# Attention scores in four quadrants of TensorE, with smaller first pieces, a scaled fold and a tail in halves, on eight cores

## The chip, the cores and the metric

The kernel runs on all 8 cores of one Trainium2 chip. Each core computes 64 of the 512 tokens to the end. The metric is the device time of the slowest core in microseconds.

## What is computed

One layer of a hybrid decoder trunk: 512 tokens, width 1024, 256 memory tokens, float32 throughout. Cut to what matters here:

```python
h = x + 0.5 * swiglu(rms(x), ffn1)                    # hidden width 2816
n = rms(h); proj = n @ w_in                           # a, g (conv), q, k, v
u = silu(layer_norm(depthwise_conv31(a * sigmoid(g))))
q, k = rope(q), rope(k)                               # 4 heads, two halves of 64 each
p1 = softmax(causal(q1 @ k1.T / 8)); p2 = softmax(causal(q2 @ k2.T / 8))
o = rms((p1 - lam * p2) @ v)
h = h + concat(u, o) @ w_out
h = h + memory_cross_attention(rms(h), rms(mem))      # w_xq, w_xkv, w_xo
h = h + 0.5 * swiglu(rms(h), ffn2)
y = rms(h)
```

## The kernel before

**Tiling.** Keys and values need all earlier tokens, so each core computes the first SwiGLU and the projections k and v for all 512 tokens; everything behind that is done for its own 64 tokens. The weights come in tiles of 1 MB (128 x 2048 float32), in the order of `PLAN`: `gu1` and `down1` interleaved, then `conv_g`, `conv_a`, `q` twice in halves, `k`, `k`, `v`, `v`, then 20 tiles of `out`, `xq`, `xk`, `xv`, `xo` (4 each), 22 of `gu2` and 11 of `down2`. SyncE issues all loads in this order (`load(n)`, L440); a load waits until the tile that held its buffer is used (`w_used`), or until the memory it reuses is free (`scores_done`, `max_done`, `xs_done`).

**Split products.** For the tiles of all tokens (`gu1`, `down1`, `k`, `v`) ScalarE writes a rounded copy `w_hi` (`hi_part`, L474), VectorE the rest `w_lo` (`low_part`, L838), and TensorE makes three fast products for each (`product`, L1233 to L1235). The activations are split alike into `n_hi` and `n_lo`. The first two tiles and x come in four pieces of two chunks (128 rows of the contraction) each, `FIRST = 4`; `first_hi` and `first_lo` (L1196) split the pieces. 28 matmuls on ones (`keep_busy(WARM_UP, 7)`, L1353) run ahead of the first product. GpSimd adds the squares of x (`add_square`), which `token_sums` sums over partitions and `spread` distributes.

**Own tokens.** The products of the 64 own tokens are full float32 and have the weights as the moving operand: `own_product` (L1240) puts chunk c in the column half c % 2 of the array, so neighbouring chunks use different halves. The two half sums in `rows` are then added and turned by `fold_rows` (through `halved`, L1251 and L1252) into `folded_out`.

**Scores.** `turn_query` writes a head's two query halves into `qd` and `qs` as blocks of a 128 x 128 matrix whose other blocks are zeros, set by GpSimd. `scores(h)` is two float32 matmuls of 128 x 128 by 512 (L1298, L1299). Rows 0 to 63 of a bank are then the first half's scores and rows 64 to 127 the second's. The order is: sum of the convolution (bank 6), scores of heads 0 and 1 (banks 4, 5), sum of squares of the layer norm (bank 7), head 2 (bank 6), the wait for `ln_copied`, and head 3 (bank 7). VectorE's `maximum(h)` (L898) masks and takes the maximum, ScalarE's `exps(h)` the exponentials, `fold_weights(h)` the weight 1/sum or -lam/sum through the column `sign`, which `fold_probs` applies.

**Scaling.** Behind `out` and `xo`, `add_own` (L944) adds the four folded chunks into `h_own`, and `own_gain` (L952) then multiplies them by the norm's gain into `op_b` or `op_a`, which the next tiles read.

**Tail.** The last tile's rows are copied at once (`copy_rows`, L509), folded, added, squared, summed, rooted, inverted, and `y` (L1191) is stored by one DMA (L466).

Of the kernel before, what the change touches and what calls it, by code (L numbers as in the profile page):

```python
# [29 lines left out]
P = 128  # L30
# [14 lines left out]
HD = 64  # L45
# [47 lines left out]

MIXED_BANK = (4, 5, 6, 7, 0, 1, 2, 3)
# [17 lines left out]
WARM_UP = 28  # L112
FIRST = 4

PIECES = 2 * FIRST - 1
# [66 lines left out]
ISSUED = [[n + 2] if n + 2 < AT["conv_g", 0] else [] for n in range(N_TILES)]  # L182

# [12 lines left out]
def hybrid_layer(nc, xT, memT, mem, positions, columns, constants, weights, out):  # L196
    base = (nc.sbuf_base + 63) // 64 * 64

    with ExitStack() as ctx:
# [96 lines left out]
        eps, lam_exp, sign = small[:, 0:1], small[:, 1:3], small[:, 3:4]  # L296
        da_gain, r_col = small[:, 4:5], small[:, 8:12]
# [8 lines left out]
        w_first = [[sem(f"w_first{n}_{p}") for p in range(FIRST - 1)] for n in range(2)]  # L306
        w_hi_act, w_lo_dve, w_used = sem("w_hi_act"), sem("w_lo_dve"), sem("w_used")
        x_landed = [sem(f"x_landed{c}") for c in range(FIRST)]
# [7 lines left out]
        chunk_squared = sem("chunk_squared")  # L316
# [17 lines left out]
        o_sq_done, o_stat, o_std, o_scaled = map(sem, ("o_sq_done", "o_stat", "o_std", "o_scaled"))  # L334
        own_added, own_gained, own_sq, own_parts, own_stat, own_std = map(sem, (
# [11 lines left out]
        y_done = sem("y_done")  # L347
# [44 lines left out]
        def first_piece(p):  # L392

            return slice(p * TILE // FIRST, (p + 1) * TILE // FIRST)

        def piece_landed(n, p):

            return w_first[n][p] if p < FIRST - 1 else w_landed[n]
# [11 lines left out]
        def _(sp):  # L410
# [31 lines left out]
            def load_piece(n, p):  # L442
                cols = first_piece(p)
                sp.dma_start(w_raw[n][:, cols], weights[n][:, cols]).then_inc(piece_landed(n, p), 16)
# [3 lines left out]
            for p in range(FIRST):  # L448

                sp.dma_start(hT[:, 2 * p:2 * p + 2, :], x_view[:, 2 * p:2 * p + 2, :]).then_inc(x_landed[p], 16)  # L450
                load_piece(0, p)
            for p in range(FIRST):
                load_piece(1, p)
# [11 lines left out]
            sp.wait_ge(y_done, 1)  # L465
            sp.dma_start(out.rearrange("(c p) t -> p c t", p=P), y[:, :, :]).then_inc(y_stored, 16)  # L466
            sp.wait_ge(y_stored, 16)

        @block.scalar
        def _(act):  # L470
# [107 lines left out]
            def ffn2_step(step, n):  # L578

                if step % 2 == 0:  # L580
                    half = step // 2
                    if 0 <= half - 1 < UNITS_2 and half % 2 == 1:
                        copy_rows("gu2", half - 1, n - 1)
# [6 lines left out]
            def after(kind, i, n):  # L590
# [48 lines left out]
                elif kind == "v" and i == 1:  # L639
# [21 lines left out]
                    o_square(0)  # L661
                    o_square(1)
                    o_root(0)
# [18 lines left out]
                elif kind == "xk":  # L682
                    if i == 0:
                        act.wait_ge(mem_spread, 1)
                        act.activation(mem_r[:, :], bank[:, 3, 0:M], ACT.Copy).then_inc(mem_r_copied, 1)
                    copy_rows("xk", 2 * i, n)
                    if i in (1, 2):
                        xk_copy(i - 1)
                    if i == 3:

                        load_table(ACT.Exp)
                        x_exps(0)
                        xk_copy(2)
# [24 lines left out]
                elif kind == "down2":  # L718
# [9 lines left out]
            def first_hi(n, p):  # L728
                cols = first_piece(p)
# [7 lines left out]
            for p in range(FIRST):  # L737
                act.wait_ge(x_landed[p], 16)
                for c in (2 * p, 2 * p + 1):
                    gained_hi(c, G_FFN1)  # L740
                first_hi(0, p)
            for p in range(FIRST):
                first_hi(1, p)
                for c in (2 * p, 2 * p + 1):
# [8 lines left out]
        def _(pool):  # L753
            pool.memset(ones[:, :], 1.0).then_inc(consts_set, 1)
            pool.memset(eps, EPS).then_inc(consts_set, 1)
            pool.memset(qd[:, :, :], 0.0).then_inc(consts_set, 1)
            pool.memset(qs[:, :, :], 0.0).then_inc(consts_set, 1)
            pool.memset(sign[0:HD, :], 1.0).then_inc(sign_set, 1)
# [9 lines left out]
            def add_square(phase, chunk):  # L768
                if phase == 0:
                    pool.wait_ge(x_landed[chunk // 2], 16)  # L770
# [62 lines left out]
        def _(dve):  # L833
# [42 lines left out]
            def turn_query():  # L876
# [11 lines left out]
                dve.wait_ge(consts_set, 4)  # L888
# [12 lines left out]
            def fold_weights(h):  # L901
# [3 lines left out]
                step(dve.tensor_tensor(weight[:, h:h + 1], inverse[:, h:h + 1], sign, ALU.mult))  # L905
# [33 lines left out]
            def add_own(phase, b, factor):  # L939
                c0, unit = 4 * b, (("out", "xo", "down2")[phase], b)  # L940
                dve.wait_ge(folded, UNIT[unit] + 1)
                if phase == 0:
# [762 lines left out]
```

## Time and profile before

| | us |
|---|---|
| three runs | 592.33, 593.5, 622.65 |
| median | 593.5 |
| the profiled execution, its own time | 591.45 |
| its span, slowest core (core 7) | 589.7 |
| spans of the other cores | 587.0 to 589.6 |

The span runs from a core's first instruction to its last; the profiled execution's own time holds 1.75 us more than the longest span. All views below are of core 7 unless they say otherwise. A float32 matmul leaves two records in the trace, one for each of its halves; a product of the split form leaves one.

### The profile page before, as it was taken

To read this page: it belongs to the slowest core of one execution; us is meant where nothing else is said; L and a number is where in the kernel's file an instruction comes from. 1 tells how busy PE (TensorE), PEld (TensorE's weight loads), DVE (VectorE), ACT (ScalarE), POOL (GpSimd) and SP (SyncE) were. 2 spreads that over 40 slices of the span, in tenths; PEclk is the share of its full clock that TensorE was granted. 3 is DMA by queue.
4 is the path that set the end of the run, shared out by engine and by line. 5 is a ranking of instruction groups with operands and counts; after the bars stand their busy time and mean duration, and the time that the engine had idled before them with its cause. 6 is when DMAs were issued, how large, how long until landed. Compare 5 with 4: busy or idle time off the path is not lost.

```text
span 589.7 us, 7645 instructions; the slowest of 8 cores (587.0 to 589.7 us)
## 1 busy us (share of the span) xinstructions
PE 575.6 (98%) x3290; PEld 425.9 (72%) x3290; DVE 269.6 (46%) x348; ACT 172.7 (29%) x236; POOL 115.3 (20%) x71
## 2 busy tenths in 40 slices
PE   8999999999999999999999999999999998999995
PEld 8777888888888888888888888647867357644442
DVE  2647665454353454344444534982942433132212
ACT  3734422232222312222213311761035323122120
POOL 1599997000000000000000000527800000000000
PEclk9999999999999999999999999999999999999999
DMA  7997132231231221322211312695469999999991
GB/s 195 329 321 260 72 144 71 78 137 71 83 131 72 103 111 71 123 92 73 71 72 71 143 71 81 226 303 183 140 215 342 323 342 345 347 334 326 334 345 46
DMA packets 18596, 106.14 MB, mean 180 GB/s; under 512 B 2817, under 2 KB 3969, under 8 KB 6658
## 3 DMA queue, kind: packets, MB, share of 16 engines
q1 hardware_dynamic: 18560, 105.65, 52.5%
q8 instruction: 26, 0.43, 0.3%
q14 instruction: 8, 0.07, 0.0%
q10 hardware_dynamic: 2, 0.00, 0.0%
HBM read 105.38 MB, written 0.26 MB: 179 GB/s over the span
## 4 chain that ended last, share of the span: by engine, by line
PE 88%; DVE 6%; DMA 2%; ACT 2%; issue 1%; SPq 0%; DVEq 0%; ACTq 0%
PE bank L1233 22%; PE bank L1235 22%; PE bank L1234 22%; PE bank L1240 15%; PE bank L1251 5%; DMA hT<-in_xT 2%; DVE n_lo L854 2%; DVE w_lo L838 2%; PE bank L1252 1%; PE bank L1298 1%; PE bank L1299 1%; DVE hT L1056 1%; PE bank L1294 0%; ACT w_hi L474 0%; DVE o_r L850 0%
## 5 line engine op out<-in xcount | busy, mean ns | idle before, releaser
L1233 PE MATMUL bank<-n_hi,w_hi 128*128 128x512 f32 x384 | 151.0, 393 | 2.7 <-DVE w_lo L1196 2.0
L1235 PE MATMUL bank<-n_hi,w_lo 128*128 128x512 f32 x384 | 149.5, 389 | 0.0
L1234 PE MATMUL bank<-n_lo,w_hi 128*128 128x512 f32 x384 | 149.5, 389 | 0.0
L838 DVE TENSOR_TENSOR w_lo<-w_raw,w_hi 128x2048 fp32r<-128x2048 f32 (+1 forms) x36 | 85.8, 2387 | 34.3 <-ACT w_hi L474 34.3
L474 ACT ACTIVATE w_hi<-w_raw 128x2048 fp32r<-128x2048 f32 (+1 forms) x36 | 66.7, 1858 | 70.8 <-PE bank L1235 68.1
L1233 PEld LDWEIGHTS bank<-n_hi,w_hi 128*128 128x128 f32 x384 | 72.1, 188 | 19.8 <-issue 2.1
L1235 PEld LDWEIGHTS bank<-n_hi,w_lo 128*128 128x128 f32 x384 | 72.1, 188 | 15.2
L1234 PEld LDWEIGHTS bank<-n_lo,w_hi 128*128 128x128 f32 x384 | 72.1, 188 | 15.0 <-issue 0.2
L1233 PE MATMUL bank<-h_hi,w_hi 128*128 128x512 f32 x176 | 68.5, 389 | 0.0
L1234 PE MATMUL bank<-h_lo,w_hi 128*128 128x512 f32 x176 | 68.5, 389 | 0.0
L1235 PE MATMUL bank<-h_hi,w_lo 128*128 128x512 f32 x176 | 68.5, 389 | 0.0
L1240 PE MATMUL bank<-w_raw,op_a 128*64 128x512 f32 x240 | 55.6, 593 | 0.8 <-DVE op_a L952 0.4
L778 POOL COPY ss<-gate 128x512 f32<-128x512 f32 x1 | 0.6, 611 | 268.8 <-ACT gate L494 268.8
L1033 DVE TENSOR_TENSOR up<-bank,r_bc 128x512 f32<-128x512 f32 x22 | 15.2, 689 | 74.5 <-PE bank L1235 74.5
L1056 DVE SCALAR_TENSOR_TENSOR hT<-bank,hT 128x512 f32<-128x512 f32 x48 | 31.9, 685 | 28.6 <-PE bank L1235 28.6
L602 ACT ACTIVATE h_hi<-hf 128x512 fp32r<-128x512 f32 x22 | 13.9, 632 | 93.5 <-DVE hf L1036 93.5
L1234 PEld LDWEIGHTS bank<-h_lo,w_hi 128*128 128x128 f32 x176 | 33.0, 188 | 6.9
L1235 PEld LDWEIGHTS bank<-h_hi,w_lo 128*128 128x128 f32 x176 | 33.0, 188 | 6.9
L1233 PEld LDWEIGHTS bank<-h_hi,w_hi 128*128 128x128 f32 x176 | 33.0, 188 | 6.8
L600 ACT ACTIVATE gate<-gate 128x512 f32<-128x512 f32 x22 | 13.9, 632 | 74.5 <-DVE gate L1031 74.5
L1240 PEld LDWEIGHTS bank<-w_raw,op_a 128*64 128x64 f32 x240 | 17.9, 137 | 23.9 <-issue 23.8
L830 POOL TENSOR_TENSOR taps_x<-u_win,par 128x992 f32<-128x992 f32 x8 | 24.7, 3126 | 17.6 <-ACT u_win L633 14.8
(214 smaller groups left out, 664.8 us busy)
## 6 DMA issues: line engine op xcount, KB each, us to landing
w_raw<-in_weights SPq DMA_DIRECT2D x93, 1024.0 KB, 14.7
hT<-in_xT SPq DMA_DIRECT2D x4, 512.0 KB, 9.5
w_raw<-in_weights SPq DMA_DIRECT2D x8, 256.0 KB, 11.8
memT_raw<-in_memT SPq DMA_DIRECT2D x1, 1024.0 KB, 24.7
w_raw<-in_weights SPq DMA_DIRECT2D x2, 512.0 KB, 3.8
mem_raw<-in_mem SPq DMA_DIRECT2D x1, 1024.0 KB, 10.7
const<-in_constants SPq DMA_DIRECT2D x1, 416.5 KB, 14.3
out_yT<-y SPq DMA_DIRECT2D x1, 256.0 KB, 2.6
```

Of the source, the lines that this page charges most:

```text
L474: act.activation(w_hi[HI_SLOT[n]][:, 0:w], w_raw[RAW_SLOT[n]][:, 0:w], ACT.Copy).then_inc(w_hi_act, 1)
L600: act.activation(gate[:, i % 2, :], gate[:, i % 2, :], ACT.Silu).then_inc(silu_done, 1)
L602: act.activation(h_hi[:, i % H_SLOTS, :], hf[:, i % 2, :], ACT.Copy).then_inc(h_hi_done, 1)
L830: pool.tensor_tensor(taps_x[m % len(taps_x)][:, :, :], windows, taps, ALU.mult).then_inc(taps_done, 1)
L838: dve.tensor_tensor(w_lo[s][:, 0:w], w_raw[s][:, 0:w], w_hi[HI_SLOT[n]][:, 0:w].bitcast(F32), ALU.subtract).then_inc(w_lo_dve, 1)
L1033: dve.tensor_tensor(up[:, b, :], bank[:, gu1_banks(i)[1], :], r_bc[:, :], ALU.mult).then_inc(up_scaled, 1)
L1056: dve.scalar_tensor_tensor(out=hT[:, c, :], in0=bank[:, 4 + j, :], scalar=0.5, in1=hT[:, c, :], op0=ALU.mult, op1=ALU.add).then_inc(hT_rea ...
L1233: pe.matmul(dst, w[0], x[0], start=first, stop=False)
L1234: pe.matmul(dst, w[0], x[1], start=False, stop=False)
L1235: return pe.matmul(dst, w[1], x[0], start=False, stop=last)
L1240: return pe.matmul(dst[half, :], x, w, start=c < 2, stop=c >= count - 2)
L1251: pe.matmul(dst[0:OWN, :], w[:, 0:OWN], x, start=start, stop=stop)
```

## The change

- Scores: `pair_scores(g)` computes heads 2g and 2g+1 together. Each 128 x 128 matmul with its zero blocks becomes two of 64 x 64, so each pair and operand (`qd`, `qs`) has four matmuls, one for each quadrant of the array: row half a, column half (a + h) % 2. The odd head's halves come out in swapped rows, so `sign` has a column for even and one for odd heads. The zeros of `qd` and `qs` are no longer set. The sum of squares stands between the two pairs, the wait for `ln_copied` ahead of the second, and VectorE copies `ln_r` right behind `maximum(0)`.
- First tile: x and tile 0 in five pieces (chunks 0, 1, 2-3, 4-5, 6-7), tile 1 in four; 22 matmuls on ones for 28. Both splits of tile 3 are issued with those of tile 2. The last three squares are added on VectorE, and GpSimd adds that sum once.
- Later sums: `token_sums(1, 3)` stands between the second and third matmul of the second `conv_a` tile instead of ahead of the tile; `spread(1, 3)` stands behind the second `q` tile instead of ahead of it. The sums of the attention's norm come for each pair of heads apart.
- Scaling at the fold: `own_gain_ahead` multiplies the old `h_own` by the gain early; `own_gain_chunks` adds folded chunk times gain to that, chunk by chunk, ahead of `add_own`; TensorE waits per chunk. The first four `gu2` tiles are ordered so that both second halves follow both first halves (`GU2`).
- Cross attention: the table load of the exponential ahead of the copy, `x_maximum(0)` ahead of `copy_rows`, `xk_copy(2)` ahead of `x_exps(0)`.
- Tail: copy, fold, add and squares of the last four chunks in two halves, with a bank each; `y` computed and stored in two halves.

```diff
+GU2 = [(0, 0), (1, 0), (0, 1), (1, 1)] + [divmod(i, 2) for i in range(4, FC)]
+LAST_FOLD = (5, 6)
-WARM_UP = 28
-FIRST = 4
-PIECES = 2 * FIRST - 1
+WARM_UP = 22
+CUTS = ((0, 1, 2, 4, 6, DC), (0, 2, 4, 6, DC))
+PIECES = len(CUTS[0]) + len(CUTS[1]) - 3
+ISSUED[0:2] = [[2, 3], []]
...
-            def scores(h):
-                pe.wait_ge(k_turned, 2 * h + 2)
-                pe.matmul(bank[:, 4 + h, :], qd[:, h, :], k_cos[:, h, :], start=True, stop=False)
-                pe.matmul(bank[:, 4 + h, :], qs[:, h, :], k_sin[:, h, :], start=False, stop=True).then_inc(scores_done, 1)
+            def pair_scores(g):
+
+                pe.wait_ge(k_turned, 4 * g + 4)
+                for q, k in ((qd, k_cos), (qs, k_sin)):
+                    for h in (2 * g, 2 * g + 1):
+                        for a in range(2):
+                            part, to = slice(a * HD, (a + 1) * HD), (a + h) % 2 * HD
+                            last = pe.matmul(bank[to:to + HD, 4 + h, :], q[part, h, a * OWN:(a + 1) * OWN], k[part, h, :],
+                                             start=k is k_cos, stop=k is k_sin)
+                        if k is k_sin:
+                            last.then_inc(scores_done, 1)
...
                         pe.wait_ge(q_done, 4)
-                        scores(0)
-                        scores(1)
+                        pair_scores(0)
                         pe.wait_ge(ln_sq_done, 1)
                         sum_over_partitions(bank[:, 7, 0:OWN],
                                             [ln_sq[:, c * OWN:(c + 1) * OWN] for c in range(CC)]).then_inc(ln_sums, 1)
-                        scores(2)
                         pe.wait_ge(ln_copied, 1)
-                        scores(3)
+                        pair_scores(1)
...
                     maximum(0)
+                    dve.wait_ge(ln_sums, 2)
+                    dve.tensor_copy(ln_r[:, :], bank[:, 7, 0:OWN]).then_inc(ln_copied, 1)
                     maximum(1)
                     fold_weights(0)
-                    dve.wait_ge(ln_sums, 2)
-                    dve.tensor_copy(ln_r[:, :], bank[:, 7, 0:OWN]).then_inc(ln_copied, 1)
...
+            def own_gain_chunks(phase, b):
+
+                dst, g, unit = (op_b, op_a)[phase], (G_XATTN, G_FFN2)[phase], (("out", "xo")[phase], b)
+                dve.wait_ge(folded, UNIT[unit] + 1)
+                dve.wait_ge(gained_ahead, phase + 1)
+                for k in range(4):
+                    c = 4 * b + k
+                    dve.scalar_tensor_tensor(out=dst[:, c, :], in0=folded_out(unit)[:, k, :],
+                                             scalar=par[:, g + c:g + c + 1], in1=dst[:, c, :], op0=ALU.mult,
+                                             op1=ALU.add).then_inc(own_gained, 1)
...
                 elif kind == "xq":
                     if i == 0:
+                        own_gain_chunks(0, 1)
                         add_own(0, 1, 1.0)
                         own_reduce(0, 0)
                         own_reduce(0, 1)
...
                 elif kind == "conv_a":
-                    last_tokens(n, i, 2)
-                    if i:
+                    last_tokens(n, i, 2, (lambda: token_sums(1, 3)) if i else None)
+                elif kind == "k":
+                    if i == 0:
                         pe.wait_ge(const_landed, 16)
                         pe.wait_ge(col_std, 2)
                         spread(1, 3)
-                elif kind == "k":
...
-                        copy_rows("down2", 1, n)
-                        own_square(2, 1)
+                        act.wait_ge(w_used, n + 1)
+                        act.wait_ge(folded, UNIT["down2", 1] - 1)
+                        for t in range(2):
+                            cols = slice(2 * t * P, 2 * (t + 1) * P)
+                            act.activation(rows[:, 1, cols], bank[:, rows_bank(("down2", 1)), cols],
+                                           ACT.Copy).then_inc(last_rows, 1)
...
+            for b in range(2):
+                sp.wait_ge(y_done, b + 1)
+                sp.dma_start(y_view[:, 4 * b:4 * b + 4, :], y[:, 4 * b:4 * b + 4, :]).then_inc(y_stored, 16)
+            sp.wait_ge(y_stored, 32)
```

## Rows read from the trace of the kernel before

**Rows 1.** The page: busy us of each engine, share of the span, instructions.

```profile
PE 575.6 (98%) x3290; PEld 425.9 (72%) x3290; DVE 269.6 (46%) x348; ACT 172.7 (29%) x236; POOL 115.3 (20%) x71
```

**Rows 2.** Spans and granted TensorE clock of the cores, the slowest.

```profile
core 7: 589.7 us, clock 0.998
```

**Rows 3.** TensorE's waits: us in total, times, longest us.

```profile
PE bank L1233 <- DVE w_lo L1196: 2.0, 2, 1.3
PE bank L1251 <- DVE xfold L988: 1.2, 1, 1.2
...
PE bank L1233 <- DVE w_lo L838: 0.7, 1, 0.7
PE bank L1294 <- DVE sq L865: 0.7, 1, 0.7
PE bank L1240 <- DVE op_a L952: 0.4, 2, 0.2
PE bank L1240 <- DVE op_a L927: 0.4, 1, 0.4
...
PE bank L1240 <- DVE op_b L952: 0.2, 1, 0.2
```

**Rows 4.** Stretches: PE, PEld, DVE, ACT, POOL busy, clock, DMA share, GB/s.

```profile
432.00:436.00 4.00, 4.00 (x25) 1.98 (x24) 1.18 (x3) 2.04 (x3) 0.00 (x0) 1.00 0.29 106
454.00:500.00 46.00, 43.34 (x541) 26.02 (x542) 16.35 (x39) 13.49 (x32) 0.00 (x0) 1.00 1.00 342
576.00:580.00 4.00, 4.00 (x22) 1.42 (x20) 0.00 (x0) 0.00 (x0) 0.00 (x0) 1.00 0.07 27
```

**Rows 5.** The last weight load: ns in the queue, start, time from start to landing.

```profile
L440 SPq DMA_DIRECT2D w_raw<-in_weights x1: 3767/3767/3767, 543.6 to 543.6; - x1
...
DMA to landing us min/median/max: 34.8/34.8/34.8
```

**Rows 6.** The chain that ended last: the last products (start us, us, records).

```profile
574.00 7.75 PE bank L1240 x36
```

**Rows 7.** Timeline of the first 20 us: TensorE, then ScalarE.

```profile
1.02 9.46 PE L1353 MATMUL bank<-ones 128*128 128x128 f32 x56 [1.02 <-POOL small L755]
...
18.22 0.47 PE L1233 MATMUL bank<-n_hi,w_hi 128*128 128x512 f32 x1 [1.33 <-DVE w_lo L1196]
...
15.30 1.34 ACT L484 ACTIVATE n_hi<-hT,par 128x512 fp32r<-128x512 f32 x2 [2.27 <-DMA hT<-in_xT]
```

**Rows 8.** Core 5: TensorE's first product, and a stretch behind it (columns as rows 4).

```profile
11.64 0.47 PE L1233 MATMUL bank<-n_hi,w_hi 128*128 128x512 f32 x1 [2.13 <-DVE w_lo L1196]
...
12.00:15.00 3.00, 3.00 (x9) 2.33 (x8) 2.28 (x4) 2.85 (x5) 0.00 (x0) 0.50 1.06 402
```

**Rows 9.** Timeline of TensorE: the second `q` tile.

```profile
395.02 1.94 PE L1240 MATMUL bank<-w_raw,n_own 128*64 128x512 f32 x8
```

**Rows 10.** The scores: the chain that ended last (two rows), then VectorE's timeline.

```profile
433.85 0.86 PE bank L1299 x2
...
439.81 0.86 PE bank L1299 x2
...
434.87 0.70 DVE L898 CUSTOM_DVE_ANT_0 bank<-bank,const 128x512 f32<-128x512 f32 x1 [1.60 <-PE bank L1299]
...
437.64 0.22 DVE L1110 COPY ln_r<-bank 128x64 f32<-128x64 f32 x1
```

**Rows 11.** Timeline of `xq`: ScalarE behind the landing of `mem_raw`, TensorE's sum.

```profile
465.35 1.06 ACT L546 ACTIVATE mem_sqs<-mem_raw 128x1024 f32<-128x1024 f32 x1
...
469.35 0.22 PE L1251 MATMUL bank<-sq_parts,ones 128*64 128x64 f32 x1
```

**Rows 12.** The tail: ScalarE's copy, the store's issue, its time to landing.

```profile
581.77 0.60 ACT L509 ACTIVATE rows<-bank 128x512 f32<-128x512 f32 x1 [6.85 <-PE bank L1240]
...
586.67 0.40 SPq L466 DMA_DIRECT2D out_yT<-y  x1
...
out_yT<-y SPq DMA_DIRECT2D x1, 256.0 KB, 2.6
```

More of the change, by code:

```diff
@@ L768, in add_square @@
             def add_square(phase, chunk):
+                if phase == 0 and chunk >= DC - 3:
+                    if chunk == DC - 1:
+                        pool.wait_ge(late_squares, 2)
+                        pool.wait_ge(ss_done, DC - 3)
+                        pool.tensor_tensor(ss[:, :], ss[:, :], square_of(0, DC - 2), ALU.add).then_inc(ss_done, 3)
+                    return
                 if phase == 0:
-                    pool.wait_ge(x_landed[chunk // 2], 16)
+                    pool.wait_ge(x_landed[0], 16)
                 else:
@@ L1199, in _ @@
             dve.wait_ge(par_landed, 16)
-            for p in range(FIRST):
-                for c in (2 * p, 2 * p + 1):
+            for p in range(len(CUTS[0]) - 1):
+                for c in chunks_of(0, p):
                     gained_lo(c, G_FFN1, c + 1)
@@ L1259, in fold_rows, with own_tile @@
                 last.then_inc(folded, 1)
[L1261 removed]
+            def own_tile(n, unit, half, x, between=None, gained_before=None):
                 for k in range(4):
@@ L1595, in use @@
                     if i == FC // 2 - 1:
-                        fold_rows("down2", 1)
-                        pe.wait_ge(own_parts, 5)
-                        pe.wait_ge(own_sq, 6)
-                        sum_over_partitions(bank[:, 0, 0:OWN], [sq_parts[:, 0, :]] + [squares[:, c, :] for c in range(4, DC)]
-                                            ).then_inc(own_stat, 1)
+                        for t in range(2):
+                            pe.wait_ge(last_rows, t + 1)
+                            for c in (2 * t, 2 * t + 1):
+                                last = halved(bank[:, LAST_FOLD[t], c * OWN:(c + 1) * OWN],
+                                              rows[:, 1, c * P:(c + 1) * P], fold_1, True, True)
+                            last.then_inc(last_folded, 1)
+                        pe.wait_ge(own_parts, 5)
+                        halved(bank[:, 0, 0:OWN], ones, sq_parts[:, 0, :], True, False)
+                        for c in range(4, DC):
+                            if c % 2 == 0:
+                                pe.wait_ge(own_sq, 6 + (c - 4) // 2)
+                            last = halved(bank[:, 0, 0:OWN], ones, squares[:, c, :], False, c == DC - 1)
+                        last.then_inc(own_stat, 1)
             pe.wait_ge(consts_set, 2)
```

169 lines of the change are left out of this document (100 added, 69 removed).

## Prediction

> **What bounds the kernel now.** I read the page's busy shares first, then the spans of the cores, TensorE's waits, a table of stretches, and the loads at the end. TensorE is busy 98% of the span [rows 1], and its waits sum to a few microseconds [rows 3]. That says "TensorE-bound", and up to the value projection it is. The table of stretches says something else of the last quarter. In 432 to 436 us the DMA engines are 29% busy; in 454 to 500 us they are 100% busy at 342 GB/s; only in 576 to 580 us do they fall to 7% [rows 4]. So from the second half of the projections the weights are one unbroken stream. TensorE uses a tile in 1.72 us (36 records, 8 to a tile, in 7.75 us [rows 6]), where 1 MB at 342 GB/s takes 3.07 us. It lives off tiles that landed ahead, and that stock shrinks to the end. How far? The last load starts at 543.6 and lands 34.8 us later, at 578.4 [rows 5]. The last products end at 581.75, so the last tile is begun at 581.75 - 1.72 = 580.03 [rows 6]. The **slack of the last tile is 1.6 us**, that of the one before some 1.3 us more (3.07 - 1.72). TensorE may come 1.6 us earlier against the stream before it waits for weights.
>
> So the change has three kinds of gains. What comes ahead of 432 us moves the stream too, as its last burst of loads is released by the first `v` tile, used there. What comes between 432 and 580 us counts up to 1.6 us. What is behind the last tile counts in full.
>
> **Ahead of the stream.**
> *First tile.* Warm-up: 56 records in 9.46 us [rows 7], 0.17 us each on average. Six matmuls less are 12 records, 2.0 us at the average; the last ones are quicker than the first, and I take 1.3, an estimate. On core 7 that buys nothing. TensorE's last stall there ends at 18.22, behind chunks 4 and 5 of x, which ScalarE gets at 15.30 [rows 7]. These bytes stand behind the same bytes in the new order, and the piece of chunks 4 and 5 has its old size. TensorE would reach them 1.3 us sooner and wait 1.3 us longer. Cores whose data come in time gain the 1.3, but the slowest core sets the metric. Two more DMA issues ahead of the rest (0.4 us each, by the store's issue [rows 12]) are hidden as long as the bytes queue behind each other, as they seem to when x lands only at 15.30; else they cost 0.8. Taken: 0; bounds -1.7 (below) to +1.3.
> *Squares.* The last three now cost GpSimd one addition for three, and VectorE two, in a stretch where it waits for the first matmul of the positions. TensorE does not wait for GpSimd's sums on core 7: among its waits [rows 3] there is none for them. Taken: 0.
> *Tile 3.* Its split is issued ahead of the normalisation's steps, and TensorE's wait of 0.7 us for `w_lo` L838 goes [rows 3]. Next late is the diagonal of `token_norm(0)`, now queued on VectorE behind a second `low_part`. I expect it just in time. Taken: 0.7; bounds -0.7 to 0.7.
> *Later sums.* TensorE's wait of 0.7 us for `sq` L865 [rows 3] goes, as the second `q` tile (1.72 us of work, shown with its pipeline's end as 1.94 [rows 9]) now stands ahead of `spread`. The sums come two matmuls later, but VectorE is busy with three `low_part` until then and is the later one. The key's tables wait for `spread`, which comes 1 us later against the `k` products; the first is needed behind 24 of them. Taken: 0.7; bounds 0.3 to 0.7.
> Sum: **1.4 us**, for TensorE and for the stream.
>
> **Within the stream.**
> *Scores.* One 128 x 128 matmul takes 0.86 us [rows 10]; there are eight. The trace has no matmuls in two row halves at once. Nearest are the column halves: a pair of chunks is four records in 7.75 / 9 = 0.86 us [rows 6], so two halves cost no more than one full one. If four quadrants do the same, the eight become four steps of 0.86, 3.44 us less. If none overlap they are sixteen, 6.9 us more. I take the overlap, as the nearest row has it. Of the 3.44 the wait for `ln_copied` keeps some. The first pair ends where head 0 ended before, at 433.85 + 0.86 = 434.71; `maximum(0)` still starts at 434.87 and ends some 0.75 later; the copy of `ln_r`, 0.22 long, moves from 437.64 to right behind it [rows 10]. The second pair starts at 436.0, where before TensorE worked on head 2, and ends at 437.8 instead of 440.67 [rows 10]: 2.85 us. What is late next, `fold_probs(0)`, has the first `v` block of twelve products ahead of it. The wait for `ln_copied` has the whole second pair and the `v` tile queued behind it; VectorE has only `maximum(0)` ahead of the copy.
> *Sums of heads apart, scaling by chunks.* The waits L927 (0.4), `op_b` L952 (0.2) and `op_a` L952 (0.4) go [rows 3]: 1.0 us. Four small operations stand for one, but TensorE follows chunk by chunk.
> *A new wait.* ScalarE's squares of `mem_raw` start at 465.35, with its landing, and stand ahead of `own_square(0, 1)` [rows 11]. `mem_raw` belongs to the stream and moves by 1.4 only, to 463.95; 1.06 us of squares [rows 11] and some 1.2 for the read of their sum, `own_square` and a reduction (estimate) bring the sum to 466.2. TensorE's sum at 469.35 [rows 11] would move by 1.4 + 2.85 + 0.6, to 464.5, and must wait 1.7.
> *Cross attention.* The 1.2 us for `xfold` L988 [rows 3] loses its table load and a copy: 1.0.
> Sum: 2.85 + 1.0 - 1.7 + 1.0 = 3.15 us. The slack lets 1.6 through; TensorE then waits for the last two tiles, 0.8 us each. Taken: **1.6**; bounds 0 to 3.
>
> A page speaks against the quadrants: in the Trainium skill, "TensorEngine Tiling (Array Packing)", Restrictions and Gotchas, different row tiles cannot access one PSUM bank at the same time. Both quadrants of a head do so here, in different partitions. By that page a step would be two of 0.86 and the scores would be as long as before, or 0.4 longer with the wait for `ln_copied`. By my sum TensorE would still be some 1.6 us early at the last tile, and the end would be the same.
>
> **Tail.** From 581.77 (copy) to the store's issue at 586.67 is 4.9 us [rows 12]. In halves the copy's first part is out 0.2 earlier, fold, addition and squares overlap, and `y` in halves lets the first store go early: I work the second issue out at 4.15 us behind the last product, 0.75 less. The landing of 256 KB took 2.6 us [rows 12]; half of it perhaps 0.25 less. Taken: **1.0**; bounds 0.2 (more instructions, two landings) to 1.5.
>
> **Sum.** 1.4 + 1.6 + 1.0 = 4.0 us: 591.45 becomes 587.45. The median shown, 593.5, is 2.05 above the profiled execution, the lowest run 0.9 above. I add 1.55, between them: **589.0**.
>
> **Rivals.**
> *The stream does not hold.* If the stock at the end is larger, or the stream faster, the whole 3.15 counts, and 4.85 without the new wait: 5.55 to 7.25 us, 585.8 to 587.5. For it: most cores have shorter spans, and their streams may end sooner. Against: core 7 is the slowest [rows 2], and its last landing leaves 1.6 us [rows 5, 6].
> *Early gains fail.* A core that waits long for its first data also loses its clock. Core 5 stood idle 2.13 us ahead of its first product, and in 12 to 15 us its granted clock was 0.50 [rows 8], the 1.2 GHz level, which cost half of the 3 us and a little more behind them, 1.7 us. On core 7 the stall grows from 0.7 to 2.0 us with the shorter warm-up. There the next stall absorbs it; on a core without one, 1.7 is lost and only the rest remains: 2.3 us, 590.7.
> *The quadrants do not overlap: slower.* Place: the scores. Price: sixteen times 0.86 for eight, 6.9 us. TensorE comes at the last tile 6.9 - 1.4 - 2.0 = 3.5 us later than before, behind its landing; less 1.0 at the tail, 2.5 us slower: 595.5. It decides from the point where the scores cost 4.4 us more than before. For it: no row has row halves at once. Against: column halves overlap fully.
> *The quadrants save nothing* but do no harm: gains as in the forecast within 0.5 us, 589.3.
>
> **How the numbers follow.** Forecast, with the last rival in it (the end is the same): 0.6. The stream does not hold: 0.15. Early gains fail: 0.18. Slower: 0.07. The forecast's own bounds reach 3 us either way with all terms at their ends; with the cases of 0.15 and 0.18 the range is 585.2 to 593.0. A gain of over 2%, about what a measurement of this kernel can tell from no change, would be 11.9 us, nearly all idle time of TensorE; a loss of it needs more than the slower rival. Faster 0.02, same 0.96, slower 0.02.
>
> **What would show it.** In the profile after: the scores in 5 to 5.5 us with the wait for `ln_copied` in it, of about 0.8 us behind `ln_r`; no waits for `sq` L865, `w_lo` L838 and the gains; a wait of 1 to 2 us at the sum in `xq`; the DMA share at 1.00 until about 575, the last landing near 577, and behind the cross attention TensorE's first waits for a DMA, under 2 us, at the last two tiles. Wrong it would be if those are missing and the last tile is begun much ahead of 578 us, if the last landing does not move with the first `v` tile, or if a granted clock under 1.00 shows in the head.

## The result, and the profile after

The changed kernel takes **589.5 us** (median of 7 runs, 588.65 to 590.43) against 593.5 for the kernel before: ratio 0.9945, interval 0.9927 to 0.9962. The ratio goes by five of the seven executions of the kernel before, whose mean is 592.8; it makes the gain 3.3 us, clear of 1 by its interval, and well under 2%. The forecast was 589.0. The profiled execution went from 591.45 to 588.65 us, 2.8 less where the sum had 4.0.

In some executions, of both kernels and in the experiments below, part or all of the chip was granted a clock of 0.81 to 0.97 and the time was longer (622.65 and 669.79 us of the kernel before are taken for such and left out of the ratio), so times at the full clock are told from the cores with 0.985 or more.

The page of the changed kernel, to set beside [rows 1]:

```profile
PE 571.9 (97%) x3294; PEld 419.9 (72%) x3294; DVE 276.6 (47%) x368; ACT 173.3 (30%) x239; POOL 111.2 (19%) x67
```

and the span of its slowest core, now core 4, beside [rows 2]:

```profile
core 4: 586.9 us, clock 0.996
```

TensorE has 3.7 us less to do, and the span is 2.8 shorter: some idle time has come back. Its waits on core 4 (us in total, times, longest us):

```profile
PE bank L1302 <- DVE w_lo L1260: 3.2, 2, 2.9
PE bank L1320 <- DVE sq_parts L1001: 2.6, 1, 2.6
PE bank L1309 <- DMA w_raw<-in_weights: 1.6, 3, 0.7
...
PE bank L1376 <- DVE ln_r L1152: 0.4, 1, 0.4
```

Against [rows 3]: the waits for `xfold`, the third tile's `w_lo`, `sq`, `op_a` and `op_b` are gone. In their place stand two new ones, the sum in `xq` (2.6) and the landing of weights (1.6), and the stall in the first tile has grown from 2.0 to 3.2.

**The scores.** The chain of core 4 (start us, us, records), to set beside [rows 10]:

```profile
431.50 1.95 PE bank L1376 x16
433.53 0.70 DVE bank L923
...
434.43 1.95 PE bank L1376 x16
```

Eight matmuls of 64 x 64, 512 columns, take 1.95 us, where four of 128 x 128 took 3.44. Both pairs take 4.88 us from first to last.

**The end of the stream.** TensorE's timeline (start us, us, line, tiles, records, idle time before):

```profile
572.96 1.94 PE L1309 MATMUL bank<-w_raw,hid 128*64 128x512 f32 x8 [0.35 <-DMA w_raw<-in_weights]
575.63 1.94 PE L1309 MATMUL bank<-w_raw,hid 128*64 128x512 f32 x8 [0.74 <-DMA w_raw<-in_weights]
578.09 1.94 PE L1309 MATMUL bank<-w_raw,hid 128*64 128x512 f32 x8 [0.51 <-DMA w_raw<-in_weights]
```

The last load and the tail, from the chain (start us, us):

```profile
543.36 34.68 DMA w_raw<-in_weights
...
580.07 0.39 ACT rows L740
...
583.40 0.42 DVE y L1254
```

The last tile lands at 543.36 + 34.68 = 578.04 and is begun at once. Before, it landed at 578.4 [rows 5] and was begun 1.6 us later. The slack is used up. Core 7 had the least of it: from the last landings and copies, the other cores of the kernel before had 1.9 to 3.5 us, and the mean of all eight was 2.6. From the copy to the end of the span is 586.9 - 580.07 = 6.8 us, on all eight cores 6.75 to 6.83; before it was 589.7 - 581.77 = 7.9 [rows 2, 12].

**The sum in `xq`.** ScalarE, then TensorE (columns as above), beside [rows 11]:

```profile
464.99 1.06 ACT L558 ACTIVATE mem_sqs<-mem_raw 128x1024 f32<-128x1024 f32 x1 [2.97 <-DMA mem_raw<-in_mem]
...
466.05 0.40 ACT L549 ACTIVATE squares<-h_own 128x256 f32<-128x256 f32 x1
...
467.13 0.27 PE L1320 MATMUL bank<-sq_parts,ones 128*64 128x64 f32 x1 [2.58 <-DVE sq_parts L1001]
```

`mem_raw` comes only 0.36 us earlier than on core 7 before, and the own square stands behind its squares. In the mean of the eight cores ScalarE starts on it 1.6 us earlier (464.1 before, 462.5 after), and the wait is 0.2 to 2.6 us, 1.6 in the mean.

**The head.** TensorE's timeline of core 4, to set beside [rows 7]:

```profile
14.56 0.47 PE L1302 MATMUL bank<-n_hi,w_hi 128*128 128x512 f32 x1 [2.91 <-DVE w_lo L1260]
...
15.10 0.40 PE L1304 MATMUL bank<-n_hi,w_lo 128*128 128x512 f32 x1
...
17.08 0.63 PE L1304 MATMUL bank<-n_hi,w_lo 128*128 128x512 f32 x1
17.50 0.63 PE L1302 MATMUL bank<-n_hi,w_hi 128*128 128x512 f32 x1
```

and its stretches (columns as [rows 4]), beside [rows 8]:

```profile
16.00:18.00 2.00, 2.00 (x6) 1.52 (x6) 1.98 (x4) 1.81 (x4) 0.00 (x0) 0.50 1.08 377
18.00:20.00 2.00, 2.00 (x8) 1.58 (x7) 2.00 (x4) 1.98 (x4) 0.00 (x0) 0.70 1.01 303
```

A little over 1 us behind the end of a stall of 2.9 the granted clock falls to 0.50, the 1.2 GHz level. A record then takes 0.63 us for 0.40, and one follows the other in 0.42 us (17.50 - 17.08). Cores 6 and 7 show the same; the other five do not.

**Where the stream's part went.** The first `v` tile is used (seen in the load issued behind it) at 430.92 on core 4, 432.21 on core 7 before: 1.3 earlier, and 1.6 in the mean of eight cores (431.05 to 429.48). `mem_raw` moved by as much in the mean (above). The last landing moved by 0.36 on the slowest core and by 0.2 in the mean (576.3 to 576.1), so 0.9 and 1.4 us are missing at the end of the stream. In this execution the weights flowed slower: 331 to 337 GB/s in 460 to 570 us (mean of the cores 334.4), against 335 to 338 before (336.6). Over 125 us of transfer that is 0.8 us of the 1.4 missing in the mean.

**The span in three parts.** The last copy of the rows starts the tail. From the first `v` tile to that copy the kernel before takes 149.6 us on each of its eight cores, so nothing but the program's own work and waits for other engines, the same on all, sets that stretch. The changed kernel takes 147.2 to 150.6, mean 148.7. The 2.8 us between the slowest cores are 1.3 ahead of the first `v` tile, 0.4 from there to the copy and 1.1 in the tail; in the mean of the cores they are 1.6, 0.9 and 1.2.

### The profile page after: what moved, and what is told of

It reads as the page before. It is cut to its first block, busy times and chain, and to the rows that moved or that the text cites. A ratio compares the mean times of both kernels' runs of the same rounds, so it can differ in the third digit from the quotient of the medians.

```text
span 586.9 us, 7680 instructions; the slowest of 8 cores (581.7 to 586.9 us)
## 1 busy us (share of the span) xinstructions
PE 571.9 (97%) x3294; PEld 419.9 (72%) x3294; DVE 276.6 (47%) x368; ACT 173.3 (30%) x239; POOL 111.2 (19%) x67
## 4 chain that ended last, share of the span: by engine, by line
PE 87%; DMA 10%; ACT 1%; DVE 1%; SPq 0%; issue 0%; DVEq 0%; ACTq 0%
PE bank L1302 23%; PE bank L1304 23%; PE bank L1303 23%; PE bank L1309 9%; DMA w_raw<-in_weights 8%; PE bank L1320 4%; DMA mem_raw<-in_mem 2%; PE bank L1348 2%; PE bank L1321 1%; PE bank L1376 1%; PE bank L1367 0%; PE bank L1361 0%; SPq L460 0%; ACT mem_sqs L558 0%; PE bank L1481 0%
## 5 line engine op out<-in xcount | busy, mean ns | idle before, releaser
L1309 PEld LDWEIGHTS bank<-w_raw,op_a 128*64 128x64 f32 x240 | 16.0, 137 | 24.0 <-issue 23.6
L1320 PEld LDWEIGHTS bank<-const,rows 128*64 128x64 f32 x232 | 16.8, 138 | 15.5 <-issue 8.1
```

The costliest lines, as they stand in the source:

```text
L1309: return pe.matmul(dst[half, :], x, w, start=c < 2, stop=c >= count - 2)
L1320: pe.matmul(dst[0:OWN, :], w[:, 0:OWN], x, start=start, stop=stop)
```

## The experiments

The theory: the end is set by the stream of weights, so whatever TensorE gains behind the first `v` tile is waited away above 1.6 us. The main rival: TensorE's own work still sets the end, and each microsecond counts.

The kernels of one occasion ran beside each other, with the kernel before among them. Occasions 2 and 3 were on different chips, so kernels of different occasions are compared by their distance to the kernel before of each. The changed kernel itself ran in the first measurement and on occasion 2, not beside the kernels of occasion 3 nor beside e1 to e6.

**Pooled cores.** Every execution lists the span of each core. Mean spans of the cores at the full clock (standard error of each 0.1 to 0.4 us, at the least, as the cores of one execution are not independent):

| kernel | occasion | cores | mean span us |
|---|---|---|---|
| changed, first measurement | 1 | 56 | 585.3 |
| before | 2 | 80 | 589.3 |
| changed (a_after) | 2 | 42 | 585.0 |
| old scores (b_old_scores) | 2 | 50 | 585.1 |
| old tail (d_old_tail) | 2 | 38 | 585.6 |
| before | 3 | 56 | 588.6 |
| long warm-up (g_warm28) | 3 | 28 | 582.7 |
| pieces, square first (f_pieces_first) | 3 | 32 | 582.0 |
| half loads, square first (h_short_first) | 3 | 32 | 580.2 |

### The scores

**e1_old_scores, b_old_scores**, the same kernel twice: the changed kernel with the scores of before.

```diff
-                        pair_scores(0)
+                        scores(0)
+                        scores(1)
...
+                        scores(2)
                         pe.wait_ge(ln_copied, 1)
-                        pair_scores(1)
+                        scores(3)
```

> The changed kernel with the scores as they were: 128 x 128 matmuls with zero blocks, eight of 0.86 us; all else of the change stays. Theory (the weight stream sets when the last tiles can be used): TensorE reaches the last tiles about 2.9 us later, most of it is taken from the wait at the sum in xq (2.6 us in the changed kernel) and from the waits for weights at the end, and the end moves by 0 to 0.5 us. Rival (the scores are on the path): 2.9 us slower, a ratio 0.005 worse than the changed kernel.

> The changed kernel with the scores as they were, against the changed kernel on the same chip. Where the granted clock is near 1.00, theory (stream): 0 to 0.5 us later; rival (scores on the path): 2.9 us later. Where the chip grants a lower clock all along, both say 3 us later, as no wait for the stream is left to cover the scores.

The first time the slowest cores were granted 0.91: 629.32 us, before 630.57, without the changed kernel beside it and without a wait for weights or `sq_parts` on any core, so what was expected of it can't be tested. The second: ratio of full-clock runs to the kernel before 0.992 (0.9871 to 0.9968), against 0.9945 for the changed kernel. In the table 585.1 against 585.0. The scores themselves (core 1, chain):

```profile
430.71 1.05 PE bank L1374 x2
431.77 0.86 PE bank L1375 x2
...
437.73 0.86 PE bank L1375 x2
```

They run from 430.71 to 438.59, 7.9 us; the quadrants take 4.88. So **3.0 us of TensorE's time are worth 0.1 us at the end** (standard error 0.3). The rival's 2.9 is out. The one profiled execution of each, on the same occasion, has 147.8 us from the first `v` tile to the last copy for the changed kernel (six cores) and 149.0 for the old scores (four); 1.3 of it stands in the stream, which took 145.6 and 147.0 us to its last landing. One execution each can't tell the 1.2 from 0.1. The waits of the old scores on core 1 show where the 3.0 go in the changed kernel: the wait at the sum in `xq` is missing altogether, that for weights is there.

```profile
PE bank L1305 <- DVE w_lo L1263: 4.4, 3, 2.4
PE bank L1312 <- DMA w_raw<-in_weights: 1.9, 3, 1.0
```

**e6_unswapped**: the two heads of a pair use the same two quadrants instead of all four. (The sign of the odd heads' weight goes with it.)

```diff
-                            part, to = slice(a * HD, (a + 1) * HD), (a + h) % 2 * HD
+                            part, to = slice(a * HD, (a + 1) * HD), a * HD
```

> The changed kernel with both heads of a pair on the same two quadrants: half a always in column half a, so only two of the four quadrants are used and two matmuls of 64 x 64 can run at once. If the overlap is one of quadrants, each pair's scores take 3.8 us instead of 1.95, 3.4 us more in all. If matmuls of 64 rows never overlapped more than two at a time, 1.95 stays. Theory (the weight stream sets the end): the end moves by at most 0.5 us in spite of the 3.4. Rival (scores on the path): 3.4 us slower, a ratio to before of 1.000.

Chain of core 7, whose granted clock was 0.89 in the mean of the span, but 1.00 here, as the stretch below shows (columns as [rows 4]):

```profile
470.11 3.58 PE bank L1376 x16
474.63 3.65 PE bank L1376 x16
...
470.00:474.00 4.00, 4.00 (x32) 1.41 (x30) 1.18 (x3) 1.91 (x3) 0.00 (x0) 1.00 0.56 197
```

The same sixteen records take 3.6 us on two quadrants and 1.95 on four. So all four work at once, and two of them are in two row halves that write one bank, in different partitions. The end: 642.33, before 642.32, ratio 1.0001 (0.9982 to 1.002). That is the number of the rival, 1.000; by the theory the end would have stayed within 0.5 us of the changed kernel's. None of the eight cores has a wait for weights left at this clock, so the case that the theory speaks of, a stream that TensorE waits for, was not there; the changed kernel was not run beside it, and the ratio gives no price of the quadrants. It fits that each microsecond counts where no such wait is left.

**e5_first_short_old**: old scores, the own square first and the half loads (both edits below), beside e6.

> Three edits to the changed kernel: the old scores (eight 128 x 128 matmuls), ScalarE's square of the own columns ahead of the squares of the memory rows, and half of the columns of the last 19 weight tiles not loaded (all products run). Against the same kernel with the quadrants, whose waits for the stream are gone too: theory and rival agree on 2.9 us more here, as nothing is left to cover the scores. Against the kernel before: if the stream is what caps the change, this kernel without the quadrants is still faster than the changed kernel with its full stream, a ratio to before of 0.990 to 0.994.

637.8 us, ratio 0.9918 (0.9897 to 0.9939). It is 4.5 us quicker than e6 with scores about as long, but two edits differ, and the mean granted clock was 0.885 against 0.889. The ratio lies in the expected 0.990 to 0.994, but no core waits for weights here either, so it doesn't show the stream as the cap. I take nothing from it about the scores.

### The stream

**h_short_first**: the last 19 tiles are loaded over half of their columns; the other half keeps what an earlier tile left there. TensorE's work is unchanged. The own square stands first.

```diff
-                sp.dma_start(w_raw[s][:, 0:width(n)], weights[n][:, 0:width(n)]).then_inc(w_landed[s], 16)
+                w = TILE // 2 if n >= AT["gu2", 12] and before is not None else width(n)
+                sp.dma_start(w_raw[s][:, 0:w], weights[n][:, 0:w]).then_inc(w_landed[s], 16)
```

> The changed kernel with the own square ahead of the memory squares, and with the last 19 weight tiles loaded over half of their columns only (the other half of each tile keeps what an earlier tile left there, so this part of the down projection is computed on wrong weights): it frees TensorE from the stream at the end, the arithmetic and its duration unchanged. Theory (the stream takes back what the parts before it give): no DMA waits at the last tiles, and the DMA waits (1.6 to 3.8 us per core) and the 2.6 us at sq_parts come out of the span, 3 to 5 us below the changed kernel: ratio to the kernel before 0.986 to 0.989. Rival (the end is TensorE's own, the DMA waits being only the last of several causes): under 1.5 us below the changed kernel, 0.992 or more.

In each execution some cores ran at the full clock: 580.2 in the mean, 8.4 us below the kernel before on the same occasion; the changed kernel is 4.3 below it on occasion 2. The difference, **4.1 us (standard error 0.4), is what the stream and the wait in `xq` together cost the changed kernel**. No run at the full clock takes only one of the two away. Core 5's waits have neither:

```profile
PE bank L1303 <- DVE w_lo L1261: 3.2, 2, 2.1
PE bank L1433 <- POOL small L777: 1.0, 1, 1.0
PE bank L1321 <- ACT rows L741: 0.5, 1, 0.5
```

From the first `v` tile to the last copy the four cores take 144.1 to 144.3 us, where the kernel before took 149.6: with the stream out of the way TensorE gains 5.4 us in this stretch. The changed kernel took 148.7 in the mean, 4.5 more than h; its two new waits sum to 3.8 in the mean of the cores (2.2 and 1.6). In a_after it took 147.8, 3.7 more.

**e2_short_stream, e4_first_short**: the half loads alone, and with the own square first.

> The changed kernel, with only half of the columns loaded for the last 19 weight tiles (9.5 MB less); all products run, on what the buffers hold. Theory: TensorE's waits for DMA at the last tiles (1.6 us on the slowest core, 2.6 to 3.8 on others) go, and the end comes 1.5 to 3 us sooner, nothing else changes. Rival (TensorE is the bound, these waits are noise of the landing): within 0.5 us of the changed kernel.

> Both: the square ahead, and half of the columns of the last 19 weight tiles not loaded. Theory: now the time saved in xq reaches the end: 3 to 5 us sooner than the changed kernel, 1.5 to 2.5 more than the short stream alone. Rival (the wait in xq was covered by a later one): as the short stream alone.

623.33 and 622.58 us, before 630.57, beside e1. They gain 7 to 8 us on the kernel before, but the mean granted clock of their cores was 0.930, that of the kernel before 0.922, about 5 us of 620 by itself. Between the two lie 0.75 us, where 1.5 to 2.5 were expected. At that clock even whole loads left no wait for weights (e1, e3), so the question can't be put there; h is the same kernel as e4 where it can.

**e3_square_first**: the own square ahead of the memory's squares.

```diff
+                        own_square(0, 1)
                         act.wait_ge(mem_landed, 16)
                         memory_squares(0)
-                        own_square(0, 1)
```

> The changed kernel with ScalarE's square of the own columns ahead of the squares of the memory rows, so that it does not stand behind the landing of mem_raw. Theory: the wait of TensorE at the sum in xq (2.6 us on the slowest core) shrinks to some 1 us, the waits for weights at the last tiles grow by as much, and the end does not move (under 0.4 us). Rival: the end comes 1.5 to 2.6 us sooner.

626.92 us beside e1, 2.4 less than e1. At that clock there was next to nothing to remove: e1 has no wait for weights or `sq_parts`, and e2, with the quadrants and the old order of the squares, has 0.3 to 0.8 us for `sq_parts` on three cores and none on five. So it tells nothing of the order of the squares. That the 3 us of scores count again where the stream has slack would fit the 2.4, but the runs of e1 alone spread by 3 us.

**a_after**: the changed kernel again, beside b and d.

> The changed kernel once more, beside the others of this call. Theory: as measured, a ratio to before of 0.993 to 0.996 where the granted clock is near 1.00. If the chip grants a lower clock all along, TensorE falls behind the stream, no wait for weights is left at the end, and the ratio tells the path of TensorE alone: scores 3 us, waits 2 us, tail 1 us, some 0.990 to 0.994. Rival (TensorE bound in both): the same ratio at either clock.

One of its eight runs had all cores at the full clock, 589.91 us, too few for a ratio; the cores at the full clock are in the table. Core 1, the slowest of those at the full clock (585.7):

```profile
PE bank L1302 <- DVE w_lo L1260: 2.8, 1, 2.8
PE bank L1320 <- DVE sq_parts L1001: 2.5, 1, 2.5
PE bank L1309 <- DMA w_raw<-in_weights: 1.6, 2, 1.1
```

The same three waits. Its stream flowed at 336.2 GB/s (six cores), as the kernel before's, and from the first `v` tile to the last landing it took 144.8 to 146.9 us on these six, 145.6 in the mean, before 145.3. So the longer stream in the first profile (146.6) belongs to that execution, not to the change: here the last landing comes at 574.9 in the mean, 1.4 earlier than before, and the gain ahead of the stream did reach its end.

### The head

**g_warm28**: the old warm-up.

```diff
-WARM_UP = 22
+WARM_UP = 28
```

> The changed kernel with the old warm-up, 28 matmuls instead of 22. Theory (the shorter warm-up widens the stall behind the first product until TensorE's clock falls): the stall ahead of the second chunk's product is about 1 to 1.3 us shorter than with 22 on the same core, and the granted clock stays at 1.00 between 12 and 20 us on the cores where the changed kernel showed 0.50 for about 3 us. What that buys ahead of the stream is 0 to 1 us at the first v tile, and as the stream sets the end, under 0.5 us in the span. Rival (the clock falls whatever the warm-up, by the stall on x chunks that come late): the 0.50 slices are still there, moved by at most 1 us.

No core of the eight shows a clock below 1.00 in 11 to 21 us, and no stall there is longer than 1.64 us. Core 0:

```profile
12.18 0.47 PE L1302 MATMUL bank<-n_hi,w_hi 128*128 128x512 f32 x1 [1.08 <-DVE w_lo L1260]
...
14.88 0.47 PE L1302 MATMUL bank<-n_hi,w_hi 128*128 128x512 f32 x1 [1.10 <-DVE w_lo L1260]
```

and its stretch:

```profile
12.00:16.00 4.00, 2.73 (x11) 2.02 (x12) 3.16 (x6) 3.68 (x6) 0.00 (x0) 1.00 1.06 398
```

Of the 48 core profiles with 22 matmuls (first measurement, a, b, d, f, h) ten show the fall to 0.50, each behind a stall of 1.99 to 3.07 us; others keep 1.00 behind stalls as long, up to 3.19. With 28 matmuls (before, g) it is one in 16, behind 2.13 us. So few cases don't prove that the warm-up makes the difference: f, on the same occasion as g and with 22, has no fall on eight cores, h two. In the first measurement and a_after, six cores with the fall use the first `v` tile at 430.2 in the mean, eight without at 428.8, 1.4 us apart. Those six also wait 0.6 us more for `w_lo`. Read from the records of core 4, eight of them follow each other in 0.42 us instead of 0.23, which is 1.6 us. So **the fall costs about 1.5 us**. The mean span is 5.9 below the kernel before, against 4.3 for the changed kernel on occasion 2. The 1.6 between is more than I expected (under 0.5). The stream was faster in this execution too (338.9 GB/s, up to 0.9 us over 125). The first `v` tile is used at 428.65 in the mean, 0.6 to 0.8 earlier than in the two profiles of the changed kernel, but at 428.63 in f, which has the short warm-up and no fall. So it is not shown that the long warm-up by itself bought anything. Two runs at the full clock gave 586.14 and 588.56.

### The tail

**d_old_tail**: copy, fold addition, squares, `y` and store in one piece each.

```diff
-                        for t in range(2):
-                            cols = slice(2 * t * P, 2 * (t + 1) * P)
-                            act.activation(rows[:, 1, cols], bank[:, rows_bank(("down2", 1)), cols],
-                                           ACT.Copy).then_inc(last_rows, 1)
+                        act.activation(rows[:, 1, :], bank[:, rows_bank(("down2", 1)), :], ACT.Copy).then_inc(last_rows, 1)
...
-            for b in range(2):
-                sp.wait_ge(y_done, b + 1)
-                sp.dma_start(y_view[:, 4 * b:4 * b + 4, :], y[:, 4 * b:4 * b + 4, :]).then_inc(y_stored, 16)
-            sp.wait_ge(y_stored, 32)
+            sp.wait_ge(y_done, 1)
+            sp.dma_start(y_view, y[:, :, :]).then_inc(y_stored, 16)
+            sp.wait_ge(y_stored, 16)
```

> The changed kernel with the tail as it was (one copy, one fold, one addition, one square, one y, one store). Theory: nothing covers the tail at any clock, 1.1 us later than the changed kernel (stretch from the last product to the end 7.95 instead of 6.85 us). Rival: the second store and the doubled instructions eat it, under 0.3 us.

Core 4, chain:

```profile
579.34 0.61 ACT rows L737
...
580.72 0.44 DVE h_own L1236
581.16 0.02 issue
581.18 0.42 ACT squares L739
...
583.31 0.69 DVE y L1243
```

From the copy to the end of the span the six cores at the full clock take 7.66 to 7.75 us, against 6.75 to 6.83: **0.93 us**, which nothing hides. The mean span is 0.6 longer (standard error 0.5).

### The last load in halves

**f_pieces_first**: the own square first, and the last tile's load in two halves with a semaphore each.

```diff
+                if n == N_TILES - 1:
+                    sp.dma_start(w_raw[s][:, 0:TILE // 2], weights[n][:, 0:TILE // 2]).then_inc(last_half, 16)
+                    sp.dma_start(w_raw[s][:, TILE // 2:TILE], weights[n][:, TILE // 2:TILE]).then_inc(w_landed[s], 16)
+                    return
...
+                        if k == 2 and n == N_TILES - 1:
+                            pe.wait_ge(w_landed[RAW_SLOT[n]], 16 * RAW_TURN[n])
```

> The changed kernel with two further edits: the last weight tile's load is issued in two column halves, each with its own semaphore, so that TensorE may begin on the first half; and in the block xq the own square stands ahead of the memory squares on ScalarE. Theory (the end is set by the weight stream): the xq wait of 2.6 us for sq_parts goes, but TensorE only waits longer for the last tiles, so that edit gives 0 to 0.5 us at the end; the half tile lands 1.5 us (0.5 MB at 342 GB/s) ahead of the whole, and the last wait shrinks by its own length, 0.5 us, unless the waits before it grow: 0 to 0.8 us. In all 0 to 1.3 us below the changed kernel, a ratio to the kernel before of 0.992 to 0.994. Rival (TensorE's own waits set the end): 2.6 us from the first edit alone, 3 us in all, 0.989 to 0.990, and DMA waits no longer than in the changed kernel.

**586.24 us** (585.21 to 586.87), ratio to the kernel before 0.9914 (0.9888 to 0.994). It is faster than the kernel before; the changed kernel was not run beside it, and its 0.9945 has an interval that overlaps this one. Core 6, the slowest (583.4), timeline:

```profile
569.18 1.94 PE L1315 MATMUL bank<-w_raw,hid 128*64 128x512 f32 x8 [0.73 <-DMA w_raw<-in_weights]
571.84 2.79 PE L1315 MATMUL bank<-w_raw,hid 128*64 128x512 f32 x12 [0.73 <-DMA w_raw<-in_weights]
575.53 1.08 PE L1315 MATMUL bank<-w_raw,hid 128*64 128x512 f32 x4 [0.89 <-DMA w_raw<-in_weights]
```

Four records instead of eight stand behind the last landing: 0.86 us by the records, as the theory has it. The wait for `sq_parts` is gone on all cores, those for weights sum to 0.7 to 2.4 us (1.6 in the mean; 2.2 and 1.6 in the two profiles of the changed kernel). The pooled gain on the changed kernel (6.6 - 4.3 = 2.3 us) is above my 0 to 1.3 and below the rival's 3. Most of it is not the edits'. No core of this profile lost its clock in the head, which is luck and not the edit (its warm-up is the short one), and the stream ran at 337.0 GB/s, a little faster than in the earlier profiles (334.4 to 336.6). The row that shares the occasion is g, which has neither edit: it uses the first `v` tile at the same time (428.65 and 428.63), takes 146.5 us from there to the last copy where f takes 146.2, and its pooled cores are at 582.7 against 582.0 (standard error 0.5). Its stream was faster by 1.9 GB/s, worth 0.7 us. That puts the two edits at 0.2 to 1 us, inside the expected 0 to 1.3; how they share it is not settled.

## Why the prediction came out as it did

The time was within 0.5 us of the median, and the bound was named rightly. That closeness is in part luck. The sum asked for 4.0 us and the profiled executions gave 2.8, 1.2 less; the 1.55 added from the profiled execution to the median was 0.85, 0.7 less; the two misses nearly cancel. Not every step of the sum held.

- *The bound and the slack.* The bound held. TensorE waits for weights at the last tiles, the last one is begun as it lands, and 3.0 us less of scores buy 0.1 (b_old_scores); without the stream and the wait in `xq` 4.1 more are to be had (h_short_first). The slack of 1.6 was that of one core, the least of the eight; their mean was 2.6. By the forecast's own slacks of 1.6 and 2.9 the last two tiles would share the wait as 1.4 and 0.2, not 0.8 each; on core 4 the last three had 0.35, 0.74 and 0.51, as they landed 2.5 to 2.7 us apart and not 3.07.
- *Scores.* Forecast 5 to 5.5 us with a wait for `ln_copied` of 0.8; measured 4.88 with 0.43. The 2.85 saved were 3.0 (7.9 in b_old_scores against 4.88). The Trainium skill, "TensorEngine Tiling (Array Packing)", Restrictions and Gotchas, has it that different row tiles cannot access one PSUM bank at the same time; here 1.95 us on four quadrants against 3.6 on two, both at a granted clock of 1.00, say they do, in different partitions, and the measurement decides.
- *New wait in `xq`.* The mechanism was right. In the mean of the cores so was the size: 1.6 for 1.7, with `mem_raw` earlier by 1.6 for 1.4. On the slowest core it was 2.6, with `mem_raw` earlier by 0.36. That it cost nothing at the end, as the stream would have taken it, is argued: no run at the full clock takes this wait away alone.
- *Sums, tile 3, cross attention.* Their waits are gone, as forecast; what is late next is not visible.
- *Ahead of the stream: the step that failed in the profile after.* It read "1.4 us, for TensorE and for the stream". At the first `v` tile 1.3 (slowest core) and 1.6 (mean) arrived. The stream's end moved by 0.36 and 0.2, and I had named just that as a sign of being wrong. Its last landing was at 578.0, not near 577. In a_after, at the rate of the kernel before, the stream takes as long as before from the first `v` tile, and its last landing is 1.4 earlier in the mean. So the loss is that of an execution with 334 instead of 337 GB/s, for 0.8 us, and the rest of the 1.4 is unexplained. I had taken the rate as a constant.
- *The first tile, taken at 0.* The clock fell on three cores of eight, the slowest among them, the other sign I had named. The sum of 1.4 came out only because cores without the fall gained more: their first `v` tile is at 428.8, 2.3 before the old mean, those with the fall at 430.2. The rival "early gains fail" priced the fall at 1.7, measured about 1.5, and had 0.18; its gain of 2.3 us is nearer to the 2.8 of the profiled executions than the forecast's 4.0, so in part it describes the slowest core of the profile after.
- *Tail.* 1.0 forecast, 1.1 in the profile, 0.93 by the experiment.
- *Sum.* 4.0 forecast; 2.8 in the profiled executions, 3.3 by the ratio, 4.0 between the medians shown, 4.3 in the pooled cores. The third uses the median of 593.5 where the ratio uses the mean of 592.8, and the last is that of the mean core, not of the slowest. The bounds were summed wrongly: with all terms at their ends the sum is -1.9 to 7.2 us, which is 5.9 below the forecast and not 3.
- *Rivals.* "The stream does not hold" fell with b and h. "The quadrants do not overlap" fell with e6. "They save nothing" is wrong as a mechanism, as they save 3.0 us of TensorE's time; its time is that of the forecast, and the end can't tell the two apart.

## What to carry to other kernels

Before costing an edit of the busiest engine, ask how early the last transfer could be used, and on every core: here 1.6 us of slack on one core, 2.6 in the mean, turned 3 us of matmuls into 0.1. What counted in full was what stands behind the last landing (the tail, 0.93 us). Fewer bytes gave back up to 4.1, with the wait in `xq`. An earlier start of the stream reached its end in one profile (1.4) and hardly in the other (0.2). The last load cut in pieces gave 0.2 to 1 together with another edit. A shorter warm-up may not be free when data come late: look at the granted clock of every core behind the first stall, as the slowest core sets the time. And compare a variant with its neighbours of the same occasion: 2.3 us between occasions were mostly not the edits'.

## What the runs showed of the hardware

- Four 64 x 64 quadrants work at the same time: sixteen records in 1.95 us, 3.6 us on two, both at a granted clock of 1.00. Two row halves wrote one bank at the same time, in different partitions.
- In the head the clock fell to the 1.2 GHz level on eleven of 64 cores (eight profiles: before, first measurement, a, b, d, f, g, h), each time behind an idle stretch of 1.99 to 3.07 us; on eighteen others as long a one, up to 3.19 us, left it at 1.00. The six profiles of e1 to e6 have it on 14 of 48, behind 2.07 to 3.86 us. The fall cost about 1.5 us.
- The rate of the same stream differs between cores and executions: 331 to 340 GB/s in 460 to 570 us by core, 334.4 to 338.9 in the mean of the cores at the full clock (the two highest on the chip of occasion 3). The latter is 1.7 us over the 125 us of the stream, half of the change.
